# Scores of an attention round issued behind the transposes of the round in front of it

## The chip, the cores and the metric

The program runs on the eight cores of one Trainium2 chip, with no traffic between them. Every core does 128 of the 1024 rows, with the same instructions in the same order on other data, and reads all earlier tokens for itself. The time is that of the device in microseconds (us), taken at the slowest core: 384.07 us in the median of three runs (383.91 to 385.89).

## What is computed

One block of a model on x of [1, 1024, 1024]: a norm, one projection, two mixers (sparse attention over three branches, and a gated recurrence), an output projection, a norm, and an MLP with squared ReLU. The parts that the change touches are the attention's:

```python
p_cmp = masked_softmax(q @ kc.T * scale, ...)     # compressed keys
p_slc = masked_softmax(q @ ks.T * scale, ...)     # selected keys: all 1024 here
p_win = masked_softmax(q @ kw.T * scale, ...)     # a window of 512 behind the row
o = g0 * p_cmp @ vc + g1 * p_slc @ vs + g2 * p_win @ vw      # for each of 8 heads
```

The recurrence (HGRN) takes gates f from a sigmoid of its projection, running products of f over the tokens, and from them, by halving of the tile (the "tree"), the matrix A of its own 128 rows; the tokens ahead come in through a state.

## The kernel before

A core's work runs in stages: the projections of keys and values; the projections of the rest in 19 units of 24 matmuls (128x512 outputs, three passes over high and low parts of fp32 numbers), among which the attention is woven; the output projection; the MLP.

The attention is 16 rounds, two for a head: an even round r does the 1024 selected keys, an odd one the 640 columns of the window and the 64 compressed keys. A round has these steps, each on an engine of its own:

- scores (TensorE, lines 1482 and 1483): four or six matmuls into two banks of PSUM;
- the row maximum with the mask (VectorE, line 1130, `maximum`), called negmax in the rows;
- the exponentials (ScalarE, line 928), into `probs`, a single buffer;
- first transposes of probs (TensorE, line 1508, `probs_T(r, 0)`), and ScalarE's copy of them into `probs_T` (line 764);
- second transposes, `probs_T(r, 1)`, and VectorE's copy of them (line 1218, in odd rounds also 1220);
- the value products (TensorE, line 1524, `values(r)`); after an odd round VectorE combines the three branches of the head in six small steps (lines 1140 to 1154, `finalize`).

The scores of the next round wait for the exponentials of this one, since they go into the same banks; the first transposes wait for the exponentials; the value products wait for both copies; the exponentials of a round wait for the transposes of the one in front, as probs is read there.

The function `schedule()` writes one list of stages at build time, and every engine walks that list and emits its share, so the list sets the order on TensorE, VectorE, ScalarE and GpSimd. `fill(n)` puts in n matmuls of the units (fillers, line 1467), and behind a unit its evacuation. Each round takes 10 + 6 + 5 fillers. `flush` puts in waiting weight splits: ScalarE makes the high part of 128x1024 weights (w_high, line 764), VectorE the low part (w_low, line 540). `due(True)` puts in one step of the recurrence's gates: gate_tanh (ScalarE, line 918), gate_f, gate_scan, gate_k (VectorE, lines 1195, 1202, 1207), one head in four rounds, the first eight rounds through. `due(False)` inside `fill` puts in the other work of the recurrence when its time has come: own_q in round 7 (TensorE transposes the core's rows of q; ScalarE, lines 942 and 764, writes hgrn_k and hgrn_q_plain), then tree levels 0 to 7 (TensorE, line 1604), kT and state. GpSimd makes products of the gates in pairs (line 761) once all four gates are there. Evacuations of the unit HQ give hgrn_q_rows (ScalarE, lines 863 and 864, VectorE, line 1238).

Of the kernel before, what the change touches and what calls it, by code (L numbers as in the profile page):

```python
# [87 lines left out]
ROUNDS = 2 * NH  # L88
# [28 lines left out]
def unit_pairs(idx):  # L117

    kind, i = UNITS[idx]
    return [PAIRS["HF"][i // 2]] if kind == "HF" else list(PAIRS[kind])  # L120


def last_unit(n):

    idx = max(i for i in range(len(UNITS)) if n in unit_pairs(i))
    pairs = unit_pairs(idx)
    return idx, UNIT_MM * (pairs.index(n) + 1) // len(pairs)
# [23 lines left out]
def schedule():  # L151

    out, pos, split_next = [], [0], [PAIRS["HF"][2]]

    def free_at(n):

        old = n - RING1
        if old < PAIRS["Q"][0]:
            return 0
        idx, mm = last_unit(old)
        return idx * UNIT_MM + mm


    chores = []
    end = lambda kind, i: (UNITS.index((kind, i)) + 1) * UNIT_MM
    for h in range(HH):  # L170
        for n, part in enumerate(("gate_tanh", "gate_f", "gate_scan", "gate_k")):
            chores.append((end("HF", 2 * h + 1) + (2, 8, 13, 21)[n], (part, h)))
    chores.append((end("HQ", 0) + 18, ("own_q", 0)))
    for l in range(len(LEVELS) + 1):
        trees = end("HQ", 0) + 31 + 8 * l
        chores.append((trees, ("tree", l)))
    last = end("HI", OWN)
    for t in range(OWN):
        chores.append((end("HI", t + 1) - 7, ("kT", t)))
        chores.append((max(end("HI", t + 1) + 8, trees + 2 + 6 * t), ("state", t)))  # L180
    chores.append((last + 8, ("state_out", 0)))
    chores += [(last + 8, ("y_sums", 0)), (last + 13, ("own_out", 0)), (last + 10, ("yT", 0)), (last + 18, ("out_roots", 0))]
    chores.sort(key=lambda c: c[0])

    gates_left = sorted(c for c in chores if c[1][0] in GATE_DVE + ("gate_tanh",))
    chores = [c for c in chores if c not in gates_left]

    def due(gates):

        queue = gates_left if gates else chores  # L190
        if queue and queue[0][0] <= pos[0] and preps_done[0] and (gates or queue[0][1][0] != "own_q" or not gates_left):
            out.append(queue.pop(0)[1])
            return True

    splits, holding = [], [True]

    def flush(n=4):
        out.extend(splits[:n])
        del splits[:n]

    def needed(at):

        idx, mm = divmod(min(at, len(UNITS) * UNIT_MM - 1), UNIT_MM)
        pairs = unit_pairs(idx)
        return pairs[mm * len(pairs) // UNIT_MM]

    def fill(n):

        while n:
            step = min(n, 2, UNIT_MM - pos[0] % UNIT_MM, len(UNITS) * UNIT_MM - pos[0])  # L210
            if step <= 0:
                break
            while splits and splits[0][1] <= needed(pos[0] + step - 1 + AHEAD):
                flush(1)
            out.append(("fill", step))
            pos[0] += step
            n -= step
            if pos[0] % UNIT_MM == 0:
                out.append(("evac", pos[0] // UNIT_MM - 1))
            while split_next[0] < (N1 if hidden_done[0] else PAIRS["HQ"][0]) and free_at(split_next[0]) <= pos[0]:  # L220
                splits.append(("split", split_next[0]))
                split_next[0] += 1
            if not holding[0]:
                flush()
            while due(False):
                pass

    preps_done, hidden_done = [False], [False]
    fill(11)
    out.append(("pre", "vc"))  # L230
    fill(15)
    out.append(("prep", "k1"))
    out.append(("pre", "kw"))
    for step in (12, 10):
        fill(step)
        flush(1)
    fill(12)
    out.append(("pre", "kc"))
    out.append(("prep", "q"))
    fill(13)  # L240
    out.append(("hidden", 0))
    hidden_done[0] = True
    fill(4)
    out.append(("pre", "ks"))
    out.append(("compressed", 0))
    fill(8)
    out.append(("pre", "q"))
    fill(11)
    preps_done[0] = True
    for r in range(ROUNDS):  # L250
        out.append(("scores", r))
        if not due(True):
            flush(1)
        fill(10)
        out.append(("probsT", (r, 0)))
        fill(6)
        out.append(("probsT", (r, 1)))
        due(True)
        flush(2)
        fill(5)  # L260
        out.append(("values", r))
    holding[0] = False
    flush()
    fill(len(UNITS) * UNIT_MM)
    out += [c for _, c in chores]
    last = out.index(("split", N1 - 1))
    del out[last]
    out.insert(out.index(("yT", 0)) + 1, ("split", N1 - 1))
    return out

SCHEDULE = schedule()
ROOTS = ["rows", "kw", "k0", "k1", "q", "out", "x1"]
ROOT_COLS = {"rows": (0, 8), "kw": (8, 18), "k0": (18, 34), "k1": (34, 50), "q": (50, 58), "out": (58, 63), "x1": (63, 64)}
# [1501 lines left out]
```

How the kernel before makes its waits and increments, by code:

```python
    def wait(self, eng):  # L318
        eng.wait_ge(self.sem, self.n)
# [155 lines left out]
    def wait_split(eng, n):  # L475
        eng.wait_ge(split_low_done, split_of(n)[2])
# [1 line left out]
    def wait_used(eng, n):  # L478
        if n in USED_AT:
            eng.wait_ge(w_used, USED_AT[n])
        elif n == PAIRS["B"][-1]:
            eng.wait_ge(proj_full, NW)
        elif n == PAIRS["A"][-1]:
            eng.wait_ge(proj_full, NW + NT)
        elif n == PAIRS["O"][3]:
            eng.wait_ge(nsa_full, 2)
        elif n < PAIRS["O"][0]:
            eng.wait_ge(proj_full, FULL_BEFORE_UNITS + last_unit(n)[0] + 1)
        elif n == PAIRS["O"][-1]:
            eng.wait_ge(mix_full, 2)
        elif n in PAIRS["U"]:
            eng.wait_ge(in_full, (n - PAIRS["U"][0]) // 4 + 1)
        else:
            eng.wait_ge(out_full, 2)
# [14 lines left out]
    def wait_slot(eng, n):  # L510
        if n < N1:
            if BEFORE1[n] is not None:
                wait_used(eng, BEFORE1[n])
        elif n - N1 < 3:
            wait_used(eng, n - 7)
        elif n - N1 < 5:
            for k in (0, 1) if n - N1 == 3 else (2, 3):
                wait_split(eng, PAIRS["O"][k])
        elif n - N1 == 5:
            eng.wait_ge(proj_full, FULL_BEFORE_UNITS + len(UNITS))
        elif n - N1 < RING2:
            wait_used(eng, n - RING2)
        else:
            wait_used(eng, n - RING2)
# [1 line left out]
    def split_high(eng, copy, n):  # L527
        raw, loaded, count = raw_of(n)
        high, _, _ = split_of(n)
        eng.wait_ge(loaded, 16 * count)
        wait_slot(eng, n)
```

## Time and profile before

| | us |
|---|---|
| median of three runs | 384.07 |
| the profiled execution | 385.86 |
| its span on the slowest core, 2 | 384.0 |
| spans of the eight cores | 381.0 to 384.0 |
| TensorE busy | 365.5 (95%) |
| VectorE busy | 261.6 (68%) |
| ScalarE busy | 202.1 (53%) |

The span runs from the first to the last instruction; 1.9 us of the profiled execution lie outside it. Busy shares of TensorE come from modelled ends of pipelined matmuls: a 512-column matmul is shown 0.39 us long, while the next one starts 0.23 us after it. An idle time in brackets behind a row is counted from the modelled end. Clock 1.00 is the full 2.4 GHz.

### The profile page before, as it was taken

To read this page: it belongs to the slowest core of one execution; us is meant where nothing else is said; L and a number is where in the kernel's file an instruction comes from. 1 tells how busy PE (TensorE), PEld (TensorE's weight loads), DVE (VectorE), ACT (ScalarE), POOL (GpSimd) and SP (SyncE) were. 2 spreads that over 40 slices of the span, in tenths; PEclk is the share of its full clock that TensorE was granted. 3 is DMA by queue.
4 is the path that set the end of the run, shared out by engine and by line. 5 is a ranking of instruction groups with operands and counts; after the bars stand their busy time and mean duration, and the time that the engine had idled before them with its cause. 6 is when DMAs were issued, how large, how long until landed. Compare 5 with 4: busy or idle time off the path is not lost.

```text
span 384.0 us, 5297 instructions; the slowest of 8 cores (381.0 to 384.0 us)
## 1 busy us (share of the span) xinstructions
PE 365.5 (95%) x1977; PEld 306.7 (80%) x1977; DVE 261.6 (68%) x478; ACT 202.1 (53%) x299; POOL 6.7 (2%) x17
## 2 busy tenths in 40 slices
PE   8799999998989899999899999999979999999996
PEld 6688888886868687877798988888847888888884
DVE  2597337989667676658645431327889989999981
ACT  3876134782374432255122122227767999998660
POOL 0000000000000000014000000000000000000000
PEclk9899999999999999999999999999999999999999
DMA  7998301313603311012523033333286999999961
GB/s 196 317 321 270 111 1 54 90 77 84 214 32 110 111 56 55 2 55 58 210 110 111 0 111 109 111 109 114 111 253 197 297 326 349 332 333 299 344 224 55
DMA packets 17449, 60.67 MB, mean 158 GB/s; under 512 B 2064, under 2 KB 2320, under 8 KB 17424
## 3 DMA queue, kind: packets, MB, share of 16 engines
q1 hardware_dynamic: 17136, 60.07, 47.6%
q8 instruction: 16, 0.26, 0.3%
q10 hardware_dynamic: 288, 0.26, 0.2%
q14 instruction: 9, 0.07, 0.1%
HBM read 59.80 MB, written 0.52 MB: 157 GB/s over the span
## 4 chain that ended last, share of the span: by engine, by line
PE 80%; DVE 10%; ACT 4%; DMA 3%; issue 2%; SPq 0%; DVEq 0%; ACTq 0%
PE ps L1364 39%; PE ps L1467 21%; PE ps L1524 5%; PE ps L1508 4%; DMA w_raw<-w_main 2%; DVE w_low L540 2%; PE ps L1565 2%; ACT probs L928 2%; DVE ps L1130 2%; PE ps L1624 2%; PE ps L1604 2%; DMA tree_masks<-c_tree 1%; PE ps L1482 1%; DVE v_low L540 1%; PE ps L1483 1%
## 5 line engine op out<-in xcount | busy, mean ns | idle before, releaser
L540 DVE TENSOR_TENSOR v_low<-v_raw,v_high 128x1024 fp32r<-128x1024 f32 x68 | 79.7, 1220 | 4.7 <-ACT v_high L764 4.5
L764 ACT ACTIVATE v_high<-v_raw 128x1024 fp32r<-128x1024 f32 x68 | 68.1, 1053 | 6.9 <-DMA v_raw<-w_main 6.9
L928 ACT ACTIVATE probs<-ps,negmax 128x1024 f32<-128x1024 f32 (+2 forms) x24 | 16.9, 739 | 86.0 <-DVE negmax L1130 86.0
L540 DVE TENSOR_TENSOR w_low<-w_raw,w_high 128x1024 fp32r<-128x1024 f32 (+1 forms) x32 | 36.8, 1170 | 10.4 <-ACT w_high L764 10.3
L1364 PE MATMUL ps<-w_high,hT_high 128*128 128x512 f32 (+2 forms) x104 | 37.4, 360 | 2.6 <-DVE w_low L540 2.0
L1364 PE MATMUL ps<-w_low,hT_high 128*128 128x512 f32 (+2 forms) x104 | 37.0, 355 | 0.0
L1364 PE MATMUL ps<-w_high,hT_low 128*128 128x512 f32 (+2 forms) x104 | 36.9, 355 | 0.0
L764 ACT ACTIVATE w_high<-w_raw 128x1024 fp32r<-128x1024 f32 (+1 forms) x32 | 31.6, 1010 | 9.7 <-PE ps L1364 5.8
L1467 PE MATMUL ps<-w_low,hT_high 128*128 128x512 f32 x88 | 36.4, 413 | 0.0
L1467 PE MATMUL ps<-w_high,hT_high 128*128 128x512 f32 x88 | 35.8, 406 | 0.0
L1467 PE MATMUL ps<-w_high,hT_low 128*128 128x512 f32 x88 | 35.6, 405 | 0.0
L1130 DVE CUSTOM_DVE_ANT_0 ps<-ps,masks 128x1024 f32<-128x1024 f32 (+2 forms) x24 | 17.9, 773 | 15.6 <-PE ps L1483 15.5
L1524 PEld LDWEIGHTS ps<-v_rows,probs_T 128*128 128x128 f32 x208 | 25.4, 192 | 1.7 <-issue 0.5
L1364 PE MATMUL ps<-v_high,x1T_high 128*128 128x512 f32 x64 | 26.0, 406 | 0.8 <-DVE x1T_low L1321 0.6
L1467 PE MATMUL ps<-hT_low,w_high 128*128 128x512 f32 x64 | 26.1, 408 | 0.0
L1467 PE MATMUL ps<-hT_high,w_high 128*128 128x512 f32 x64 | 25.5, 398 | 0.0
L1467 PE MATMUL ps<-hT_high,w_low 128*128 128x512 f32 x64 | 25.2, 394 | 0.0
L1524 PE MATMUL ps<-v_rows,probs_T 128*128 128x65 f32 x208 | 25.0, 271 | 0.1
L1364 PE MATMUL ps<-v_high,x1T_low 128*128 128x512 f32 x64 | 25.1, 392 | 0.0
L1364 PE MATMUL ps<-v_high,hiddenT_high 128*128 128x512 f32 x64 | 25.0, 391 | 0.0
L1364 PE MATMUL ps<-v_low,x1T_high 128*128 128x512 f32 x64 | 24.9, 389 | 0.0
L1364 PE MATMUL ps<-v_high,hiddenT_low 128*128 128x512 f32 x64 | 24.9, 389 | 0.0
(215 smaller groups left out, 699.2 us busy)
## 6 DMA issues: line engine op xcount, KB each, us to landing
v_raw<-w_main SPq DMA_DIRECT2D x68, 512.0 KB, 9.4
w_raw<-w_main SPq DMA_DIRECT2D x28, 512.0 KB, 4.9
x_raw<-xT SPq DMA_DIRECT2D x7, 512.0 KB, 11.3
w_raw<-w_cmp SPq DMA_DIRECT2D x4, 512.0 KB, 4.7
w_raw<-w_b SPq DMA_DIRECT2D x4, 280.0 KB, 9.9
x<-x_own SPq DMA_DIRECT2D x1, 512.0 KB, 7.5
out<-x SPq DMA_DIRECT2D x2, 256.0 KB, 2.1
tree_masks<-c_tree SPq DMA_DIRECT2D x1, 448.0 KB, 5.2
```

Of the source, the lines that this page charges most:

```text
L540: eng.tensor_tensor(low[:, 0:w], raw[:, 0:w], high[:, 0:w].bitcast(F32), ALU.subtract).then_inc(split_low_done, 1)
L764: copy = lambda o, i: act.activation(o, i, ACT.Copy)
L928: ins = act.activation(probs[:, c:c + w], SCORES[:, c:c + w], ACT.Exp, bias=negmax[:, 2 * i + n:2 * i + n + 1], scale=-1.0)
L1130: ins = dve.tensor_tensor_reduce(sv, sv, masks[:, m:m + w], -1.0, 3.0e38, ALU.add, ALU.min, negmax[:, 2 * r + n:2 * r + n + 1])
L1364: ins = nc.tensor.matmul(o, a[i], b[j], start=first and n == 0, stop=last and n == 2, skip_group_check=True)
L1467: ins = nc.tensor.matmul(o, a, b, start=s == 0, stop=s == UNIT_MM - 1, skip_group_check=True)
L1482: nc.tensor.matmul(o, QT_H[g][:, i, :], keys[:, cols], start=True, stop=False, skip_group_check=True)
L1508: ins = nc.tensor.transpose(ps[0:keys, 4, n * P:(n + 1) * P], probs[:, c:c + keys], eye)
L1524: ins = nc.tensor.matmul(ps[:, 6, o:o + DK + 1], pT[:, n // 4, n % 4 * P:(n % 4 + 1) * P], v, start=n == 0 or tiles[n - 1][3] != which, st ...
L1565: ins = nc.tensor.matmul(ps[:, HID_BANK[kv], 0:NG * CW - 1], raw1[c % RAW1][:, n % 8 * P:(n % 8 + 1) * P], pairs[:, kv, n % 8, :, :].rearr ...
L1604: ins = nc.tensor.matmul(ps[:, 7, h * P:(h + 1) * P], hk[:, h, :], (qf if i == 0 else hq)[:, h, :], start=True, stop=True, skip_group_chec ...
L1624: ins = nc.tensor.matmul(ps[:, 7, cols], kdT[:, i % 2, cols], vs_[:, i % 2, cols], start=i == 0 and h == 0, stop=i == OWN - 1, skip_group_ ...
```

## The change

The list is written in another order. Before, a round was: scores, a gate step or one split, 10 fillers, first transposes, 6 fillers, second transposes, a gate step, two splits, 5 fillers, values. Now the scores of round 0 and ten fillers stand ahead of the loop, and a round is: first transposes, a gate step or a split, 6 fillers, second transposes, scores of the next round, a gate step, two splits, 5 fillers, values, 10 fillers. No instruction is added or taken away on any engine. All stages are emitted from the list, so the maximum and the exponentials move with the scores.

```diff
     preps_done[0] = True
+    out.append(("scores", 0))
+    fill(10)
     for r in range(ROUNDS):
-        out.append(("scores", r))
+        out.append(("probsT", (r, 0)))
         if not due(True):
             flush(1)
-        fill(10)
-        out.append(("probsT", (r, 0)))
         fill(6)
         out.append(("probsT", (r, 1)))
+        if r + 1 < ROUNDS:
+            out.append(("scores", r + 1))
         due(True)
         flush(2)
         fill(5)
         out.append(("values", r))
+        fill(10 if r + 1 < ROUNDS else 0)
```

The diff adds three lines above all of this in the file, so every later line number is three higher in the new kernel.

VectorE from the second copy of round 1 to the maximum of round 2, before (ISA is the maximum, w_low the low parts, coef and nsa_out finalize):

```order
L1218 COPY probs_T<-ps 128x128
L1220 COPY probs_T<-ps 64x128
L1207 SCALAR_TENSOR_TENSOR hgrn_f<-hgrn_f,hgrn_suffix 128x896
L540 TENSOR_TENSOR w_low_58<-w_raw_67,w_high_51 128x1024
L540 TENSOR_TENSOR w_low_59<-w_raw_68,w_high_52 128x1024
L1140 RECIPROCAL coef<-ps 128x3
L1142 TENSOR_TENSOR coef<-coef,gates 128x2
L1143 TENSOR_TENSOR coef<-coef,gates 128x1
L1148 TENSOR_SCALAR nsa_out<-ps,coef 128x64
L1151 SCALAR_TENSOR_TENSOR nsa_out<-ps,coef,nsa_out 128x64
L1154 SCALAR_TENSOR_TENSOR nsa_out<-ps,coef,nsa_out 128x64
L1130 ISA ps,negmax<-ps,masks 128x1024
```

The same place now, from the scan of that round on:

```order
L1205 SCALAR_TENSOR_TENSOR hgrn_suffix<-hgrn_f,zero 128x896
L1221 COPY probs_T<-ps 128x128
L1223 COPY probs_T<-ps 64x128
L1133 ISA ps,negmax<-ps,masks 128x1024
L1133 ISA negmax 128x1
L1210 SCALAR_TENSOR_TENSOR hgrn_f<-hgrn_f,hgrn_suffix 128x896
L543 TENSOR_TENSOR w_low_58<-w_raw_67,w_high_51 128x1024
L543 TENSOR_TENSOR w_low_59<-w_raw_68,w_high_52 128x1024
L1143 RECIPROCAL coef<-ps 128x3
```

The maximum went from behind gate_k, two low parts and finalize to directly behind the copies; the scan of round 1, which stood behind that round's own maximum, stands ahead of the copies.

ScalarE in round 7, from the copy of the first transposes to the exponentials of round 8, before:

```order
L764 ACTIVATE probs_T<-ps 128x512
L764 ACTIVATE w_high_51<-w_raw_66 128x1024
L764 ACTIVATE w_high_52<-w_raw_67 128x1024
L942 ACTIVATE hgrn_k<-hgrn_f 128x512
L764 ACTIVATE hgrn_q_plain<-ps 128x512
L872 ACTIVATE hgrn_v_own<-ps,roots 128x512
L928 ACTIVATE probs<-ps,negmax 128x1024
```

And now:

```order
L767 ACTIVATE probs_T<-ps 128x512
L931 ACTIVATE probs<-ps,negmax 128x1024
L767 ACTIVATE w_high_51<-w_raw_66 128x1024
L767 ACTIVATE w_high_52<-w_raw_67 128x1024
L945 ACTIVATE hgrn_k<-hgrn_f 128x512
L767 ACTIVATE hgrn_q_plain<-ps 128x512
L875 ACTIVATE hgrn_v_own<-ps,roots 128x512
```

The exponentials of round 8 went ahead of the two high parts and of the copies that the first tree matmul reads.

## Rows read from the trace of the kernel before

**Rows 1.** The page: its head, and busy time of each engine (share) xinstructions.
```profile
span 384.0 us, 5297 instructions; the slowest of 8 cores (381.0 to 384.0 us)
...
PE 365.5 (95%) x1977; PEld 306.7 (80%) x1977; DVE 261.6 (68%) x478; ACT 202.1 (53%) x299; POOL 6.7 (2%) x17
```

**Rows 2.** Stretches: their length, each engine's busy time, clock, DMA share, GB/s.
```profile
112.50:267.00 154.50, 148.90 (x909) 127.64 (x908) 85.32 (x184) 51.74 (x72) 5.88 (x6) 1.00 0.25 85
285.00:341.00 56.00, 54.62 (x257) 44.36 (x258) 51.73 (x67) 50.34 (x69) 0.00 (x0) 1.00 0.93 303
```

**Rows 3.** Waits of TensorE, 105 to 272 us: waiting, releaser, total, times, longest.
```profile
PE ps L1508 <- ACT probs L928: 5.4, 6, 1.8
```

**Rows 4.** Timeline of TensorE: start, duration, instruction, idle before it and releaser.
```profile
122.75 0.64 PE L1508 MATMUL ps<-constants,probs 128*128 128x128 f32 x4
...
130.32 0.39 PE L1467 MATMUL ps<-hT_high,w_high 128*128 128x512 f32 x1
132.50 0.66 PE L1508 MATMUL ps<-constants,probs 128*128 128x128 f32 x4 [1.79 <-ACT probs L928]
...
140.76 0.40 PE L1467 MATMUL ps<-hT_high,w_high 128*128 128x512 f32 x1
141.00 0.62 PE L1508 MATMUL ps<-constants,probs 128*128 128x128 f32 x4
...
149.60 0.66 PE L1508 MATMUL ps<-constants,probs 128*128 128x128 f32 x4 [0.65 <-ACT probs L928]
...
166.83 0.66 PE L1508 MATMUL ps<-constants,probs 128*128 128x128 f32 x4 [0.83 <-ACT probs L928]
...
176.33 0.66 PE L1508 MATMUL ps<-constants,probs 128*128 128x128 f32 x4 [0.84 <-ACT probs L928]
...
186.69 0.66 PE L1508 MATMUL ps<-constants,probs 128*128 128x128 f32 x4 [1.07 <-ACT probs L928]
```

**Rows 5.** Timeline of VectorE, 121.4 to 131.5 us.
```profile
121.52 2.02 DVE L1202 TENSOR_TENSOR_SCAN hgrn_suffix<-hgrn_f,zero 128x896 f32<-128x896 f32 x1
...
125.03 0.29 DVE L1218 COPY probs_T<-ps 128x128 f32<-128x128 f32 x1 [0.89 <-PE ps L1508]
...
125.44 1.07 DVE L1207 SCALAR_TENSOR_TENSOR hgrn_f<-hgrn_f,hgrn_suffix 128x896 f32<-128x896 f32 x1
126.44 2.35 DVE L540 TENSOR_TENSOR w_low<-w_raw,w_high 128x1024 fp32r<-128x1024 f32 x2
128.71 0.16 DVE L1140 RECIPROCAL coef<-ps 128x3 f32<-128x3 f32 x1
...
130.02 1.22 DVE L1130 CUSTOM_DVE_ANT_0 ps<-ps,masks 128x1024 f32<-128x1024 f32 x1
...
131.16 0.69 DVE L1232 TENSOR_TENSOR hgrn_f<-ps,row_roots 128x512 f32<-128x512 f32 x1
```

**Rows 6.** Timeline of ScalarE: exponentials of round 2; from round 7's high parts on.
```profile
131.33 1.11 ACT L928 ACTIVATE probs<-ps,negmax 128x1024 f32<-128x1024 f32 x1 [5.41 <-DVE negmax L1130]
...
177.51 2.00 ACT L764 ACTIVATE w_high<-w_raw 128x1024 fp32r<-128x1024 f32 x2
...
179.93 0.59 ACT L764 ACTIVATE hgrn_q_plain<-ps 128x512 f32<-128x512 f32 x1
```

**Rows 7.** Timeline of VectorE, the two low parts of round 6.
```profile
170.68 2.77 DVE L540 TENSOR_TENSOR w_low<-w_raw,w_high 128x1024 fp32r<-128x1024 f32 x2
```

**Rows 8.** Timeline of TensorE in round 7: second transposes, value products, first tree matmul.
```profile
178.21 0.38 PE L1508 MATMUL ps<-constants,probs 128*128 128x128 f32 x2
...
180.02 1.22 PE L1524 MATMUL ps<-v_rows,probs_T 128*128 128x65 f32 x10
...
184.10 1.05 PE L1604 MATMUL ps<-hgrn_q_plain,hgrn_k 128*128 128x128 f32 x8
```

**Rows 9.** Timeline of GpSimd, 160 to 200 us.
```profile
170.84 6.28 POOL L761 TENSOR_TENSOR hgrn_f<-hgrn_f 128x256 f32<-128x256 f32 x6 [131.62 <-DVE hgrn_f L1195]
```

**Rows 10.** Waits of the queue that issues the loads, whole span.
```profile
SPq L715 <- DVE v_low L540: 71.1, 54, 11.2
```

## The prediction, made before the changed kernel was run

> **What bounds the kernel now.** I read the page's busy shares first: TensorE is busy 95% of the span, every other engine far less [rows 1], so a gain has to come out of TensorE's idle time or out of its work. The change removes no work; it is worth the idle time that it closes, less what it opens. Next the table of stretches: from 112.5 to 267 us, which is the sixteen attention rounds, TensorE is busy 148.9 of 154.5 us, at a granted clock of 1.00, the level of 2.4 GHz [rows 2]. Then who waits for whom in that stretch: nearly all of TensorE's idle time is one wait, the first transposes of a round waiting for ScalarE's exponentials, six times, 5.4 us [rows 3]. The timeline gives them one by one [rows 4]: 1.79, 0.65, 0.83, 0.84 and 1.07 us in rounds 2, 4, 6, 7 and 8; the sixth, what is left of the 5.4, is in round 0.
>
> Why rounds 2 to 8 only: the stretch ahead of round 2's transposes on VectorE [rows 5] shows the product gate_k (1.0 us), two low parts of weights (126.44 to 128.71, 2.27 us) and the six small steps of finalize (128.71 to 130.02, 1.31 us), and only then the row maximum at 130.02. Round 2's scores were written before 128.3, since ten filler matmuls follow them and the last starts at 130.32 [rows 4]. The exponentials begin 1.31 us after the maximum [rows 6], the transposes 2.48 us after it. So the scores lie ready while VectorE is at other work, and ten fillers of 0.23 us do not cover both. From round 9 on no splits, gate steps or scans stand in that queue, and no such wait is left.
>
> **What the change does to that chain.** On TensorE the scores of round r+1 now stand behind the second transposes of round r. Between them and their own first transposes lie five fillers, the value products of round r and ten fillers: at 0.23 us a filler and at least 1.2 us for the products [rows 8] that is 1.2 + 1.2 + 2.4 = 4.8 us, where ten fillers gave 2.4 us. On VectorE the maximum stands directly behind the copy of the second transposes, ahead of gate, low parts and finalize. From the end of the scores about 0.2 us (estimate: a matmul is 0.39 long at a pitch of 0.23 us, so its end trails by 0.16 [rows 4]) and then the 2.48 us of maximum and exponentials are needed, 2.7 in all: 2.1 us to spare. All five waits should close. The page counts idle time from a matmul's modelled end; by starts, round 2's gap is 132.50 - 130.32 = 2.18 us where an undisturbed one is 141.00 - 140.76 = 0.24 [rows 4], so the loss is 1.94, not 1.79. With the same 0.15 added to each, the five are 5.18 + 0.75 = **5.9 us**. Round 0's wait stays: nothing ahead of it moves. The number of matmuls and of changes between kinds of matmul on TensorE stays the same, so its own work costs nothing more. I add 0.2 us for short hold-ups that do not show as waits (bounds 0 and 0.4; the first transposes after a stall last 0.66 us, the undisturbed 0.62).
>
> **What is queued behind the maximum and the exponentials.** VectorE: gate, low parts, finalize, evacuations and, in odd rounds, the scan. The heaviest case, round 1 into 2, counted from the maximum's start: maximum 1.14 and gate 1.0; the low parts need ScalarE's high parts, which now come after the exponentials, 1.31 + 1.0 + 1.0 = 3.3; two low parts 2.27, to 5.6; finalize 1.31, to 6.9; one evacuation 0.65, to 7.5. An undisturbed odd round is 132.50 - 1.94 less the start of round 1's transposes (122.75, one round ahead), 7.8 us, and the next copy is wanted some 0.8 us before the next maximum, at 7.1. So that copy is about 0.4 to 0.9 late (the larger end if the scan of the round before has held the maximum back), and the value products, which stand behind scores and five fillers (2.1 us for a 0.7 us copy), still have some 0.5 us to spare. Cost nothing, with that cover; if it is gone, each 0.1 us more is paid by TensorE. Rounds 2 to 5 have one low part or none and are lighter.
>
> ScalarE: the high parts of the weights wait for the exponentials instead of running ahead of them. Those weights are used several rounds later, and the loads behind them wait for the low parts, not the other way; no cost. But one other thing stands in that queue. In round 7 ScalarE does, in this order, transposes' copy, [new: exponentials of round 8], two high parts, the copy hgrn_k and the copy hgrn_q_plain, and TensorE's first tree matmul reads both. In the trace the high parts begin at 177.51, hgrn_q_plain is done at 179.93 + 0.59 = 180.52; the tree starts at 184.10 [rows 6, 8], 7.8 us after the round's transposes began at 176.33 [rows 4]. That distance on TensorE stays, since the scores only change places within it. With the new order, counted from 176.33: VectorE comes out of round 6 like this (from that round's first transposes): second transposes at 1.9 [rows 4, 8], scores 1.2 and 0.2 more, so the maximum at 3.3; 3.3 until the high part is there, as above; two low parts 2.3; the product hgrn_q_rows 0.8; 9.7 in all, and a round of 8.5 (132.50 to 141.00) less leaves 1.2. Then the scan 1.95 and two small copies 0.4 [rows 5] put the maximum of round 8 at 3.55; the exponentials 1.3 later and 1.0 long, to 5.85; then the 3.0 us from the first high part to hgrn_q_plain's end (177.51 to 180.52): 8.9. TensorE is there at 7.8: **a new wait of 1.1 us**. It is 1.6 if the two low parts of round 6 take as much longer as two did beside GpSimd's products of the gates [rows 7, 9]: 2.77 against 2.35 us [rows 5], 0.4 to 0.5. Bounds 0.7 (both estimates of 0.2 the other way) and 1.6; I take 1.2, nearer to the sum without the 0.5, as only one of the two low parts is likely to meet GpSimd again.
>
> GpSimd's six products now begin ahead of both low parts of round 6, not after the first one's start: 170.84 against 170.68 in the trace [rows 7, 9]. If each low part had to wait out one of them, 6.28 / 6 = 1.05 us on average, the maximum of round 8 would come 2.1 us later and the tree wait be 3.2 (rival c); the pair that met them lost 0.4 to 0.5 instead. The Trainium skill speaks for the larger price: SBUF — State Buffer, section "Who interferes with whom", says that a VectorE instruction with two inputs in SBUF and a GpSimd instruction that reads SBUF shut each other out, and the later one to issue is blocked until the first is done. The 2.77 us agree with it in kind; how much one low part can lose when GpSimd is first, the rows here don't show.
>
> **What follows the rounds.** From 285 to 341 us TensorE is busy 54.6 of 56 us, VectorE 51.7, ScalarE 50.3, DMA share 0.93 [rows 2]. All four could hold the end back. But the loads wait for their buffers, 54 times for a low part [rows 10], and the first of them for the filler units of the rounds, so the whole stage should begin earlier by the same amount. Sum: 5.9 + 0.2 - 1.2 = **4.9 us**. The profiled execution took 385.86 us (its span 384.0), 1.8 above the median of 384.07, whose cores must lie nearer the fastest, 381.0 [rows 1]. The saving is the same on either: 385.9 would become 381.0, the median 384.07 becomes **379.2 us**.
>
> **Rivals.** (a) The tree wait is hidden too, if VectorE is free sooner than I count: 384.07 - 6.2 = 377.9. For it: my count adds up estimates of 0.2 us. Against: it must be a whole microsecond off. (b) VectorE's queue overflows in the heavy rounds (0 to 2, 6 to 8): copies come late and value products wait 0.5 to 1 us, some three times: 380.7 to 382.2. For it: the margin is only 0.5. Against: only two such pairs, light rounds between. (c) GpSimd blocks both low parts of round 6: the tree wait is 3.2 in place of 1.2, 381.2. For it: GpSimd is first now. Against: the pair in the trace lost 0.5. (d) The stage from 285 us does not start earlier, as loads set its pace: the gain is given back, 383 to 384.5. For it: DMA share 0.93. Against: the loads themselves wait for buffers. (e) Slower: VectorE falls behind in every round that splits weights, seven of them, so that each time the value products wait out a whole low part, 1.13 us, 7.9 us in all against 4.9 gained: 387.1. It decides from about 1.2 us more VectorE work in a round than I count (the spare 0.5 and 0.7 each). The rows give no sign of that much. That the change does not do what it says is excluded by the order of instructions: every maximum stands ahead of the low parts.
>
> **Numbers.** Forecast 0.67 (own range 378.6 to 380); (a) 0.06, (b) 0.13, (c) 0.04, (d) 0.06, (e) 0.04. Range 377.8 to 381.3: forecast, (a) and most of (b). About 0.5% (1.9 us) is what a measurement can tell from no change. Faster by more: forecast, (a), (c) and all but the end of (b), 0.88; the same: (d) and that end, 0.08; slower 0.04.
>
> **What would show it.** Right: the waits of the first transposes for the exponentials are gone but for round 0's; a wait of about 1.2 us by the first tree matmul for ScalarE's hgrn_q_plain; rounds of 8.5 and 7.8 us throughout; VectorE's low parts behind the maximum. Wrong: waits of value products for VectorE's copies (b, e); a gap at 285 us or more idle time behind it (d); a shorter or no tree wait (a), a longer one (c).

## The result, and the profile after

The changed kernel takes 379.26 us in the median where the kernel before takes 383.99 in the same comparison: 0.9854 of the time, with a 95% interval of 0.982 to 0.9889, 4.7 us less. Executions in which the cores of one die ran with a lower clock over most of their length are left out of the times below, and of the traces of such executions (e1, e2, e12, and e6 in the old order) only the cores of the other die are read. Where an experiment has few other executions, its traces decide: the distance from the first scores of round 0 to the transposes of nsa_out behind round 15 on TensorE, which repeats within 0.1 us over the cores as long as their clock stays at 1.00. It is 156.3 to 156.4 us before and 151.5 to 151.6 after: 4.8 less.

The page of the changed kernel, against [rows 1]:

```profile
span 377.4 us, 5297 instructions; the slowest of 8 cores (375.5 to 377.4 us)
...
PE 363.0 (96%) x1977; PEld 306.6 (81%) x1977; DVE 261.4 (69%) x478; ACT 202.4 (54%) x299; POOL 4.9 (1%) x17
```

Stretches of it, for [rows 2]: from round 0's first transposes to those of nsa_out, now 112.5 to 260.55 us, and the 56 us that stand as far behind them as 285 to 341 did. (Before, on this core, the first of these ran at 114.27 and the last at 267, so the stretch of [rows 2] holds 1.8 us ahead of them.)

```profile
112.50:260.55 148.05, 146.48 (x902) 127.48 (x903) 85.67 (x183) 50.97 (x71) 4.02 (x6) 1.00 0.27 93
278.60:334.60 56.00, 54.93 (x258) 44.59 (x259) 51.68 (x68) 50.61 (x69) 0.00 (x0) 1.00 0.91 300
```

The later stage came forward unchanged, so the gain has to be looked for in the rounds. The waits of TensorE there, 105 to 272 us, for [rows 3]:

```profile
PE ps L1607 <- ACT hgrn_k L945: 0.8, 1, 0.8
PE ps L1485 <- ACT qT_high L767: 0.8, 1, 0.8
PE ps L1527 <- DVE probs_T L1223: 0.8, 1, 0.8
PE ps L1511 <- ACT probs L931: 0.3, 1, 0.3
```

Of six waits for exponentials, 5.4 us, one of 0.3 is left, round 0's; the wait of the first scores for qT_high was there before. Two are new: the first and the third line. The timeline of TensorE at round 2's transposes (for [rows 4]), at the tree, and at round 15's values:

```profile
128.58 0.39 PE L1470 MATMUL ps<-hT_high,w_high 128*128 128x512 f32 x1
128.81 0.60 PE L1511 MATMUL ps<-constants,probs 128*128 128x128 f32 x4
...
130.65 0.60 PE L1511 MATMUL ps<-constants,probs 128*128 128x128 f32 x4
...
177.23 0.39 PE L1470 MATMUL ps<-w_low,hT_high 128*128 128x512 f32 x1
178.40 1.13 PE L1607 MATMUL ps<-hgrn_q_plain,hgrn_k 128*128 128x128 f32 x8 [0.78 <-ACT hgrn_k L945]
...
254.59 0.40 PE L1470 MATMUL ps<-w_high,hT_low 128*128 128x512 f32 x1
255.75 1.30 PE L1527 MATMUL ps<-v_rows,probs_T 128*128 128x65 f32 x10 [0.76 <-DVE probs_T L1223]
```

By starts, as the prediction counted, the tree loses 178.40 - 177.23 - 0.23 = 0.94 us and round 15's values 255.75 - 254.59 - 0.23 = 0.93. The first stands where the prediction put it. ScalarE in round 7, for [rows 6]:

```profile
174.29 1.11 ACT L931 ACTIVATE probs<-ps,negmax 128x1024 f32<-128x1024 f32 x1 [3.34 <-DVE negmax L1133]
175.30 2.00 ACT L767 ACTIVATE w_high<-w_raw 128x1024 fp32r<-128x1024 f32 x2
177.20 0.62 ACT L945 ACTIVATE hgrn_k<-hgrn_f 128x512 f32<-128x512 f32 x1
177.72 0.58 ACT L767 ACTIVATE hgrn_q_plain<-ps 128x512 f32<-128x512 f32 x1
```

The second was not in the prediction. VectorE in round 15:

```profile
253.39 1.22 DVE L543 TENSOR_TENSOR w_low<-w_raw,w_high 128x1024 fp32r<-128x1024 f32 x1 [7.18 <-ACT w_high L767]
254.54 0.68 DVE L1281 COPY hgrn_kT<-ps 128x512 f32<-128x512 f32 x1
255.14 0.28 DVE L1221 COPY probs_T<-ps 128x128 f32<-128x128 f32 x1
255.34 0.27 DVE L1223 COPY probs_T<-ps 64x128 f32<-64x128 f32 x1
```

In the loop's new body a split may stand between the first and the second transposes of a round (the diff's `flush(1)`). In round 15 that is split 27, which used to stand behind the second ones. VectorE waits for its high part, and the copies that the values want wait behind its low part.

### The profile page after: what moved, and what is told of

Its sections match the earlier page's. It is cut to its first block, busy times and chain, and to the rows that moved or that the text cites. A ratio compares the mean times of both kernels' runs of the same rounds, so it can differ in the third digit from the quotient of the medians.

```text
span 377.4 us, 5297 instructions; the slowest of 8 cores (375.5 to 377.4 us)
## 1 busy us (share of the span) xinstructions
PE 363.0 (96%) x1977; PEld 306.6 (81%) x1977; DVE 261.4 (69%) x478; ACT 202.4 (54%) x299; POOL 4.9 (1%) x17
## 4 chain that ended last, share of the span: by engine, by line
PE 81%; DVE 8%; DMA 4%; ACT 4%; issue 3%; SPq 0%; ACTq 0%; DVEq 0%
PE ps L1367 39%; PE ps L1470 21%; PE ps L1527 6%; PE ps L1511 3%; PE ps L1607 2%; DMA w_raw<-w_main 2%; PE ps L1486 2%; PE ps L1485 2%; DMA w_raw<-w_cmp 2%; PE ps L1627 2%; DVE w_low L543 2%; DVE v_low L543 1%; ACT w_high L767 1%; PE ps L1698 1%; DVE ps L1133 1%
## 5 line engine op out<-in xcount | busy, mean ns | idle before, releaser
L767 ACT ACTIVATE probs_T<-ps 128x512 f32<-128x512 f32 x16 | 9.6, 599 | 36.1 <-PE ps L1511 36.1
## 6 DMA issues: line engine op xcount, KB each, us to landing
x_raw<-xT SPq DMA_DIRECT2D x7, 512.0 KB, 11.7
```

What stands on the lines that cost most here:

```text
L767: copy = lambda o, i: act.activation(o, i, ACT.Copy)
```

## The experiments

**Split 27 back behind the second transposes of round 15 (e1).**

```diff
-        if not due(True):
+        if not due(True) and r + 1 < ROUNDS:
             flush(1)
```

> The new kernel, with the split of weights 27 put back behind the second transposes of round 15, where it stood before the change. In the new kernel's trace TensorE's value products of round 15 wait 0.76 us (0.93 by starts) for VectorE's copy, which stands behind that split's low part. Theory A (the split that slipped ahead of the copies is the cause): that wait is gone, nothing else changes, 379.26 - 0.9 = 378.4 us. Rival B (the copy is late because VectorE still has kT and the evacuations to do there): the wait stays at 0.5 us or more, 379.0 to 379.3 us.

The wait of the values is gone, the other three stand as they were, and the distance is 150.53 us, 1.0 under the changed kernel's 151.57. So the second new wait is split 27's place and nothing else. Two executions took 378.48 and 378.58 us.

**Splits 25 and 26 moved from round 7 to round 9 (e2)**, out of the way of the tree's inputs on ScalarE.

```diff
-        if not due(True):
+        if not due(True) and r != 8:
             flush(1)
...
-        flush(2)
+        flush(0 if r in (7, 8) else 2)
```

> The new kernel, with the two splits 25 and 26 moved from round 7 to round 9, so that ScalarE makes hgrn_k and hgrn_q_plain right behind the exponentials of round 8. Theory A (the first tree matmul waits, 0.78 us or 0.94 by starts, because the two high parts, 1.9 us, now stand behind the exponentials and ahead of those copies): the wait goes, 379.26 - 0.9 = 378.3 us, and the wait of round 15's value products stays at 0.76. Rival B (the exponentials alone, waiting for VectorE's maximum, are enough to make the copies late): 0.5 us or more of the wait stays, 378.8 to 379.3 us.

The first tree matmul waits no more, so the two high parts were what held it. But the distance is 151.90, 0.3 longer, and the one execution took 379.48 us, over both expectations, as another wait opened (core 1, TensorE, then VectorE):

```profile
198.28 1.16 PE L1607 MATMUL ps<-hgrn_q,hgrn_k 128*128 128x128 f32 x8 [1.08 <-DVE hgrn_A L1275]
```

```profile
195.99 1.23 DVE L543 TENSOR_TENSOR w_low<-w_raw,w_high 128x1024 fp32r<-128x1024 f32 x1 [2.13 <-ACT w_high L767]
...
197.80 0.42 DVE L1275 COPY_PREDICATED hgrn_A<-tree_masks,ps 128x256 f32<-128x256 int32 x1
```

In round 9 a low part stands ahead of a tree level's three operations, and the next level waits for them. The conflict had moved, not gone. The same two edits together (e3):

> Both edits of the two runs beside it: split 27 behind the second transposes of round 15, splits 25 and 26 in round 9. If the two new waits are independent and both go, 379.26 - 0.94 - 0.93 = 377.4 us, and TensorE's only waits from 105 to 260 us are the two of round 0 (0.77 for the queries, 0.26 for the exponentials). If closing one opens the other or a later one, 378.3 us or more.

The distance is 150.87: split 27's microsecond is gained, the 1.1 us wait of the tree stands, so closing one wait had opened a later one. Two executions took 378.17 and 379.10 us.

**The queues alone (e4)**: TensorE keeps the order of before; the gate step and the splits of rounds 0 to 6 are put behind the next scores in the list, so that the maximum goes ahead of them as in the changed kernel.

```diff
     for r in range(ROUNDS):
         out.append(("scores", r))
+        if 0 < r < 8:
+            due(True)
+            flush(2)
...
-        due(True)
-        flush(2)
+        if r >= 7:
+            due(True)
+            flush(2)
```

> TensorE's order is that of the kernel before; only the queues change: in rounds 0 to 6 the gate step and the splits behind the second transposes stand behind the next scores, so that VectorE's maximum goes ahead of them. Theory (the order on VectorE matters, but the ten fillers are still too short a cover): gate step and low parts no longer hold the maximum, finalize still does, 1.3 us, in even rounds; round 2's wait falls from 1.8 to about 0.7, those of rounds 4 and 6 stay near 0.6, round 8's near 0.9, round 7's goes; about 2.6 of the 5.9 us are gained, 381.4 us. Rival (only the cover on TensorE counts): the waits stay 5.4 us in all and the time 384.

Neither theory: 394.84 us, 1.0249 of before (1.0211 to 1.0288), and a distance of 164.9 to 166.3 us. The waits for exponentials fell to 1.4 us (core 1), further than the first theory had it, and that theory is right that far. But value products now wait 5.6 us, three times, for VectorE's copies, and second transposes 2.6 us for ScalarE's. From a round's scores to the value products behind them, and so for the maximum, what now stands behind it and the copy, the old order on TensorE has 21 fillers and the transposes; the new one has five fillers more, the value products of the round in front and the scores of the next. TensorE on core 1 in round 1, and two stretches of it (length, busy times, clock, DMA share, GB/s):

```profile
124.51 0.40 PE L1471 MATMUL ps<-hT_high,w_low 128*128 128x512 f32 x1
127.27 1.30 PE L1528 MATMUL ps<-v_rows,probs_T 128*128 128x65 f32 x10 [2.37 <-DVE probs_T L1224]
...
130.55 0.63 PE L1471 MATMUL ps<-hT_low,w_high 128*128 128x512 f32 x1
130.97 0.63 PE L1471 MATMUL ps<-hT_high,w_low 128*128 128x512 f32 x1
```

```profile
120.00:124.50 4.50, 4.17 (x21) 3.04 (x20) 3.16 (x5) 3.25 (x5) 0.00 (x0) 1.00 0.13 15
128.60:132.00 3.40, 3.40 (x11) 2.68 (x11) 2.90 (x9) 0.31 (x1) 0.00 (x0) 0.56 0.03 12
```

After that wait the granted clock is 0.56 in a stretch of 3.4 us, most of it at the 1.2 GHz level, and fillers follow each other in 0.42 us where they took 0.23. So the wait costs more than the 2.37 us that it lasts.

**TensorE's order alone (e5)**: the scores stand behind the second transposes as in the changed kernel, but the gate step and the splits stay ahead of them in the list, and so ahead of the maximum.

```diff
         out.append(("probsT", (r, 1)))
-        if r + 1 < ROUNDS:
-            out.append(("scores", r + 1))
         due(True)
         flush(2)
+        if r + 1 < ROUNDS:
+            out.append(("scores", r + 1))
```

> TensorE's order is that of the changed kernel (but scores now stand behind the splits of the list); on VectorE and ScalarE the gate step and the splits stay ahead of the maximum, as before. Theory (the longer cover of 4.8 us does most of it alone): waits for exponentials of at most 0.4 us, in round 2 and perhaps 7, no tree wait smaller than 0.3 missing only if the high parts run ahead; the time is within 0.8 us of the changed kernel, 378.8 to 379.9. Rival (the order on VectorE decides): the waits of rounds 2, 4, 6, 7, 8 stay above 0.5 each and the time is 381.5 or more.

The time is that of before: 385.56 us, a ratio of 1.0002 (0.998 to 1.0023). The theory's first half held, and the rival fell: of the waits for exponentials round 2's 0.50 us (0.4 expected) and round 0's are left, 0.8 in all, so the longer cover closes them almost alone. Its time did not hold. The expectation gave the tree wait no size; it is 2.96 us. TensorE, then VectorE on core 1:

```profile
177.53 0.39 PE L1470 MATMUL ps<-w_low,hT_high 128*128 128x512 f32 x1
180.87 1.13 PE L1607 MATMUL ps<-hgrn_q_plain,hgrn_k 128*128 128x128 f32 x8 [2.96 <-ACT hgrn_k L945]
```

```profile
175.07 2.35 DVE L543 TENSOR_TENSOR w_low<-w_raw,w_high 128x1024 fp32r<-128x1024 f32 x2
177.34 1.22 DVE L1133 CUSTOM_DVE_ANT_0 ps<-ps,masks 128x1024 f32<-128x1024 f32 x1
```

The two low parts hold the maximum, the exponentials wait for it, and hgrn_k stands behind the exponentials. On six of eight cores the clock then falls (core 2):

```profile
174.00:177.00 3.00, 3.00 (x21) 2.70 (x20) 3.00 (x4) 0.00 (x0) 0.00 (x0) 1.00 0.40 99
181.00:184.00 3.00, 3.00 (x13) 2.69 (x13) 1.87 (x8) 0.10 (x1) 0.00 (x0) 0.50 0.33 117
```

The distance is 154.7 us on the two cores whose clock stayed and 156.1 to 156.3 on the six: a fall costs 1.4 to 1.6 us. The slowest core sets the time, so the fall ate what the order had gained.

**The same without splits 25 and 26 in round 7 (e12)**; they go to round 12:

```diff
-        if not due(True):
+        if not due(True) and r < 8:
             flush(1)
...
-        flush(2)
+        flush(0 if 7 <= r < 12 else 2)
```

> The kernel of e5_cover (new order on TensorE, low parts and gate steps still ahead of the maximum), with splits 25 and 26 moved from round 7 to round 12. Theory (in e5 the two low parts ahead of the maximum of round 8, 2.27 us, made the tree wait 2.96 long, and that wait made the clock fall): the tree waits 0.7 us, no core shows a clock under 1 between 170 and 200 us, from the first scores to the transposes of nsa_out it is 152.4 us on every core (e5: 154.7 to 156.3), and the time 379.8 to 380.6. Rival (the clock falls for another reason, or another step holds the tree): 383 or more.

```profile
178.41 1.13 PE L1607 MATMUL ps<-hgrn_q_plain,hgrn_k 128*128 128x128 f32 x8 [0.69 <-ACT hgrn_k L945]
```

The tree waits 0.69 us as expected, and between 170 and 200 us the clock stays at 1.00 on the six cores read. The distance is 151.3 to 151.4, one microsecond under the 152.4 expected: the edit also keeps split 27 behind the second transposes of round 15, which I had not counted and which the first experiment priced at 1.0. One execution took 378.83 us. So with these three splits elsewhere, the order on TensorE alone does what the change did. What moving these splits would give in the old order was not run.

**Low parts computed twice (e6)** in the eleven splits of the rounds, in the changed kernel and in the kernel before:

```diff
                     ...
+                    if 16 <= i < 27:
+                        split_low_once_more(dve, i)
```

> The changed kernel with the low parts of the eleven splits of the rounds computed twice by VectorE: 1.13 us more each, two more in rounds 0, 1, 6 and 7, one in rounds 2, 3 and 5. Theory (VectorE has about 0.5 us to spare in the heavy rounds, as the prediction counted): value products wait for copies in rounds 1, 2 and 7 (1.1 to 2.5 us each), the first tree matmul waits about 2 us in place of 0.8, and the whole is 5 to 8 us longer than the changed kernel. Rival (VectorE has ample room now, the spare was undercounted): waits grow by less than 2 us in all, and so does the time.

> The kernel before, with the low parts of the same eleven splits computed twice (1.25 us each by e6_after's trace, 2.5 a pair). Theory (in the old order every low part stands ahead of a maximum and nothing covers it): waits for exponentials grow by about 2.5 us in rounds 2, 7 and 8 and by 1.2 in rounds 4 and 6, and open in rounds 1 and 3 with 1 us or more; in all 9 to 12 us more, in the rounds with over 3 us of wait the clock falls as well, and the time is 393 to 400. Rival (the old order has room on VectorE, as it is busy 68% of the span): 388 or less.

A pair of low parts now takes 2.5 us more. Changed kernel, TensorE on core 1, rounds 1, 2, 7 and the tree:

```profile
126.17 1.30 PE L1539 MATMUL ps<-v_rows,probs_T 128*128 128x65 f32 x10 [1.59 <-DVE probs_T L1235]
136.87 1.97 PE L1539 MATMUL ps<-v_rows,probs_T 128*128 128x65 f32 x16 [0.95 <-DVE probs_T L1233]
...
179.87 1.30 PE L1539 MATMUL ps<-v_rows,probs_T 128*128 128x65 f32 x10 [1.04 <-DVE probs_T L1235]
185.06 1.13 PE L1619 MATMUL ps<-hgrn_q_plain,hgrn_k 128*128 128x128 f32 x8 [1.77 <-ACT hgrn_k L955]
190.49 1.16 PE L1619 MATMUL ps<-hgrn_q,hgrn_k 128*128 128x128 f32 x8 [2.00 <-DVE hgrn_A L1261]
```

With 2.5 us more the values of round 1 lose 1.59 us and the 0.15 of the modelled end, so some 0.8 us was to spare there (2.5 - 1.74). The waits of the values and of the first tree matmul are about as expected; the 2.00 us of a later tree level and the falls of the clock were not. The kernel takes 392.06 us, 12.8 more than the changed one in the first comparison, over the 5 to 8 expected (the kernel before took 385.7 beside it, 1.7 more than there); the distance is 161.3 to 163.0 us on the cores whose clock fell once in the rounds, 162.9 to 165.5 where it fell twice. In the old order the waits for exponentials reach (core 1):

```profile
PE ps L1520 <- ACT probs L938: 17.1, 7, 3.8
```

17.1 us against 5.4, 11.7 more, within the 9 to 12 expected, and the clock falls four or five times on each core, so that the distance is 174.1 to 176.9 and the spans alone, 399.7 to 402.3, reach the 400 allowed for the time or pass it. For 11 x 1.25 = 13.8 us of work on VectorE the old order pays 18 to 21 us, the new one 10 to 14: the new order also makes the kernel less sensitive to it.

**All of it together (e11, e13)**: splits 25 and 26 in round 12 and 27 back, as above, and for round 0's two waits four fillers more ahead of the loop, two more behind the scores of round 0, one fewer behind the values of rounds 0 to 5.

```diff
-    fill(11)
+    fill(15)
     preps_done[0] = True
     out.append(("scores", 0))
-    fill(10)
+    fill(12)
...
-        fill(10 if r + 1 < ROUNDS else 0)
+        fill(9 if r < 6 else 10 if r + 1 < ROUNDS else 0)
```

Those fillers had been tried first with 25 and 26 in round 9 (e9):

> Both edits, and six fillers moved to round 0: 15 in place of 11 ahead of its scores, 12 in place of 10 behind them, and 9 in place of 10 behind the value products of rounds 0 to 5. Theory A (cover in the rounds is now larger than needed, 2.1 us spare, so one filler of 0.23 us fewer costs nothing there, while in round 0 the waits for the queries, 0.77 or 0.93 by starts, and for the exponentials, 0.26 or 0.41, close): 377.4 - 1.3 = 376.1 us. Rival B (VectorE's queue in rounds 1 and 2 is at its limit, so shorter rounds make the value products wait): 0.3 to 1 us comes back, 376.5 to 377.4 us.

Round 0's waits went, no value product waited, and the distance was 149.4, with the tree's 1.1 us still in it. Yet two executions took 379.07 and 379.39 us, over both expectations and as the changed kernel does: in each, one core had a span of 377.3 and 377.6 us, at a clock of 0.995, where the others took 373.8 to 375.3 (some of them at 0.995 too). In the traced one that core's clock fell between 12 and 18 us, long before the rounds. Then with the splits in round 12:

> The changed kernel with splits 25 and 26 put behind the scores of round 13 (the tree is over by then), split 27 back behind the second transposes of round 15, four fillers more ahead of the loop, two more behind the scores of round 0, and nine for ten behind the values of rounds 0 to 5. Theory (each wait left over stands for a step in the wrong place of a queue, and no other step needs these places): no wait of the tree for hgrn_k, none of a tree level for VectorE above 0.3, none of the values of round 15, none in round 0; from the first scores to the transposes of nsa_out 148.4 us against 151.6, and the time about 3 us under the changed kernel, 376 to 376.8. Rival (the late high and low parts of 25 and 26 hold back loads that the later stage wants): the same waits close, but a gap opens behind 285 us and the time stays at 378.5 to 379.5.

> The changed kernel unaltered, beside the version e13 below on one chip. Theory: 378.5 to 379.5 us, 4.7 under the kernel before. Rival (part of the gain in the first comparison was chance): under 3.5 us.

> The kernel of e11_both again, beside the changed kernel. Theory (the 3.5 us that the trace of e11 shows less between the first scores and the transposes of nsa_out, 151.57 against 148.08, reach the end): 3.0 to 3.8 us under the changed kernel, 375.2 to 376.2. Rival (the stage behind 285 us gives a part back): at most 1.5 us under it.

The waits of TensorE over 0.4 us, 105 to 290 us, that are left, both behind the rounds:

```profile
PE ps L1367 <- DVE yT_low L1316: 1.0, 1, 1.0
PE ps L1680 <- DVE x L1338: 0.7, 1, 0.7
```

The distance is 148.1, 3.5 under the changed kernel. The first comparison gave 377.18 us, 0.4 over the expectation, and a ratio of 0.9783 (0.9747 to 0.9819), as the kernel before was slower there too, 385.7. In the second it took 375.56, 375.75 and 375.96 us beside 379.04 and 379.33 of the changed kernel and 383.58 to 385.51 of before: 0.9779 of before (0.9756 to 0.9802), 3.4 us under the changed kernel. (The changed kernel itself is 5.0 us under the median of before there, 384.2, so its gain in the first comparison was not chance.) ("Behind the scores of round 13" is in round 12, as the new order has it.) Both rivals of this version fell: the late splits held no loads back, and the later stage gave nothing back.

## Why the prediction was right or wrong, point by point

**The five waits (5.9 us).** Held. Round 2's transposes now start 0.23 us behind the last filler. Rounds 0 to 6 last 8.4 to 8.5 and 7.8 us in turn; "throughout" was too much, since from round 7 on the tree and the state lengthen them to 8.7 to 12.5. e5 shows which half did it: the cover on TensorE closes them almost alone. The prediction credited both halves together.

**Short hold-ups (0.2).** They came to 0.48: two of about a quarter microsecond, ahead of round 8's values and round 12's transposes (0.46 and 0.48 us between starts, where 0.23 is usual), closed too.

**The tree wait (1.2).** Held in place and cause, as e2 shows, at 0.94 us; it is not hidden, so (a) fell. (Its sum is 5.9 + 0.2 = 6.1, not 6.2.)

**"From round 9 on no splits, gate steps or scans stand in that queue."** This step failed. It is true of the maximum's queue before, but the new list also puts a split ahead of a round's second copy, in round 15 split 27, and there that cost 0.93 us, as e1 shows. The prediction's sum has no term for it. With it the sum would have been 4.0 us and the time 380.1, still in the range but outside the forecast's own 378.6 to 380. That the time came out at the forecast is luck: the two terms above were off the other way, by 0.28 and 0.26. The sum with the measured terms is 5.9 + 0.48 - 0.94 - 0.93 = 4.5 us; the traces show 4.8 from round 0's transposes to those of nsa_out (152.6 and 147.8 us), and where the other 0.3 lie stays open.

**"The saving is the same on either."** It was not. The median fell by 4.7 as reckoned, but 385.86 became 379.21, 6.65 less, not 381.0. The longest spans of before, 384.0 and 383.7, belong to two cores, 2 and 5, whose clock had fallen at the start, after waits of 2.00 and 1.8 us for a weight's low part (before, core 2, then core 1 in the same stretch):

```profile
13.00:16.00 3.00, 3.00 (x9) 2.31 (x8) 2.03 (x2) 1.82 (x4) 0.00 (x0) 0.51 0.96 312
```

```profile
13.00:16.00 3.00, 3.00 (x21) 2.72 (x20) 1.35 (x2) 1.81 (x3) 0.00 (x0) 1.00 1.00 342
```

In the changed kernel's profiled execution no core has such a fall, though core 5 waits 1.9 us in that place, so the wait alone is not shown to be its cause. The rounds of core 2 began at 114.27 us before and at 112.52 now. So 1.9 of the 6.65 us are not the change's work.

**VectorE's margin (b, e).** The copy of round 2 came late as counted, but harmed nothing:

```profile
124.20 1.23 DVE L1133 CUSTOM_DVE_ANT_0 ps<-ps,masks 128x1024 f32<-128x1024 f32 x1
...
127.62 2.36 DVE L543 TENSOR_TENSOR w_low<-w_raw,w_high 128x1024 fp32r<-128x1024 f32 x2 [1.18 <-ACT w_high L767]
...
131.81 0.68 DVE L1221 COPY probs_T<-ps 128x512 f32<-128x512 f32 x1
```

```profile
133.15 1.89 PE L1527 MATMUL ps<-v_rows,probs_T 128*128 128x65 f32 x16
```

It starts 0.56 us after the transposes end (130.65 + 0.60), inside the 0.4 to 0.9, and ends at 132.49, 0.66 ahead of the value products, where the prediction counted some 0.5 to spare. Rival (e)'s mechanism is real: e6 made value products wait in rounds 1, 2 and 7 with 2.5 us more a pair, over the 1.2 that the prediction set as the edge, and the clock falls with it, which no price held.

**GpSimd (c).** The six products began ahead of both low parts of round 6, as reckoned. The pair took 2.47 us (167.65 to 170.12) where an undisturbed one takes 2.36, and the 0.4 to 0.5 at the upper bound did not come. The two low parts one by one, then GpSimd's products of 32 and 16 columns beside them:

```profile
167.65 1.29 DVE L543 TENSOR_TENSOR w_low<-w_raw,w_high 128x1024 fp32r<-128x1024 f32 x1 [1.34 <-ACT w_high L767]
168.86 1.26 DVE L543 TENSOR_TENSOR w_low<-w_raw,w_high 128x1024 fp32r<-128x1024 f32 x1
```

```profile
167.94 1.10 POOL L764 TENSOR_TENSOR hgrn_f<-hgrn_f 128x32 f32<-128x32 f32 x1
169.12 1.07 POOL L764 TENSOR_TENSOR hgrn_f<-hgrn_f 128x16 f32<-128x16 f32 x1
```

The product of 16 columns while VectorE was idle (e5, core 2):

```profile
168.51 0.22 POOL L764 TENSOR_TENSOR hgrn_f<-hgrn_f 128x16 f32<-128x16 f32 x1
```

Beside a low part a product lasts some five times as long and ends within 0.1 us of the low part's end (169.04 against 168.94, 170.19 against 170.12): it is GpSimd that waits. The products halve from 256 to 8 columns, and the two longest, 0.61 and 0.40 us, were over at 167.48, ahead of the low parts, which were left with short ones to wait out. So (c) fell by its price: 6.28 / 6 = 1.05 us was no product's own length but held GpSimd's waiting for VectorE. The rule of the Trainium skill (SBUF — State Buffer, "Who interferes with whom"), by which the later of the two is blocked until the first is done, agrees with these rows.

**The later stage (d).** Shifted whole, as the two stretches show.

## What to carry to other kernels

Moving a step ahead of others on one engine needs two looks: what cover it gains on the engine that waits, and what now stands behind it in every queue that the list feeds; here neither half alone gave anything as the splits stood (ratios 1.0002 and 1.0249), both together 4.7 us; with three splits elsewhere TensorE's half alone came to the same (e12). After such a move read the order of every rarely used step, the last round's too, since a helper that fills gaps (`flush`) can land it ahead of what is waited for. Where a wait is left, ask which single piece of work stands in front, and move that one to a stretch where nobody waits: two splits and a third moved gave two of the further 3.4 us.

## What the runs showed of the hardware

Waits of TensorE cost more than they last. After the 2.37 us of e4 (on five of eight cores) and the 2.96 of e5 (on six) the granted clock stood at the 1.2 GHz level for some 3 us; in e5 that lost 1.4 to 1.6 us beyond the wait, which the two cores with the same wait and no fall did not lose. Behind the 1.79 us of [rows 4] it stayed at 1.00, and behind the 1.59 us of e6 it fell on three of eight cores (core 1: 0.60 from 127.5 to 130.5 us), so the length of one wait does not tell it alone; what else does stays open. None of the predicted prices held such a term.
